# Last chunk first in a two-pass expert layer, residual in slices, gate stores from another queue

## The diff under test

Chunk 7 is taken first in the second pass. Its activations are written by the gelu straight into `wch[0]` and are neither stored nor loaded; its 4 MB of gates come in one load (`growf`), and VectorE weighs it in 16 tiles, for each of which the first group of matmuls waits by itself. The first chunk's products are copied into `hacc` instead of added; the residual comes in 32 slices of 256 KB through ScalarE's queue and is added in chunks 2 to 5. The gate stores are issued by ScalarE. The weighing of later chunks stands at other places in VectorE's order.

```diff
+    growf = sb(S, "growf", [16, 1024], BF16)
+    hsl = [sb(MN + 2 * KB * i, "hsl%d" % i, [512]) for i in range(4)]
+    chunks = [7] + list(range(7))
+    weighed_at = {(1, 2): 0, (2, 0): 1, (2, 6): 2, (3, 4): 3}
 # TensorE, second_pass
-                    if dc == 0:
+                    if c and dc == 0:
                         pe.wait_ge(w_made.sem, w_made.at((c, 3)))
-                group(("v2", c, dc, n), [...])
+                for b in range(16):
+                    if (c, dc, n) == (0, 0, 0):
+                        pe.wait_ge(w_made.sem, w_made.at((0, b)))
+                    mm = pe.matmul(psum[B.bank(key)][:, :], lhsT=wch[c % 2][:, b, n * 128:(n + 1) * 128],
+                                   rhs=vt[dc % 2][:, b, :], start=b == 0, stop=b == 15)
 # ScalarE, first_pass
+                dst = hs[eb % NHS] if eb < 112 else wch[0][:, eb - 112, :]
+                if u == 224:
+                    act.wait_ge(pack_made.sem, pack_made.at(7))
-                act.activation(out=hs[eb % NHS][:, half * 512:(half + 1) * 512], in_=psum[B.bank(key)][:, :],
+                act.activation(out=dst[:, half * 512:(half + 1) * 512], in_=psum[B.bank(key)][:, :],
+                        if j == 31:
+                            act.wait_ge(*B.emptied(("G", n, 30)))
+                            act.wait_ge(*B.emptied(key))
+                            act.dma_start(out=gate_d[:, :, n * 128:(n + 1) * 128], in_=gst[n % 2]
+                                          ).then_inc(gate_sent[n % 2].up(n), 16)
 # ScalarE, second_pass
+            for c in range(4):
+                for n in N8:
+                    residual_slice(c, n)
 # VectorE, second_pass
+            dve.wait_ge(growf_in.sem, growf_in.at("g"))
+            for b in range(16):
+                for half in range(2):
+                    dve.wait_ge(*B.emptied(("u", 2 * (112 + b) + half)))
+                w = wch[0][:, b, :]
+                dve.tensor_tensor(out=w, in0=w, in1=growf[:, b, :], op=ALU.mult).then_inc(w_made.up((0, b)))
+                if c == dc + 2:
+                    dve.wait_ge(*B.emptied(("v2", c - 1, dc, n)))
+                    dve.wait_ge(hsl_in[n % 4].sem, hsl_in[n % 4].at((dc, n)))
+                    dve.tensor_tensor(out=ha, in0=ha, in1=hsl[n % 4], op=ALU.add).then_inc(hsl_used.up((dc, n)))
+                if c == 0:
+                    dve.tensor_copy(out=ha, in_=psum[B.bank(key)][:, :]).then_inc(B.emptied(key)[0])
-                if c < 7 and n == 5:
-                    weigh(c + 1, dc)
+                if c < 7 and (dc, n) in weighed_at:
+                    weigh(c + 1, weighed_at[dc, n])
 # SyncE
-        for u in range(256):
-            ...
-            if u == 8 * WIN + 16:
-                chunk(0)
-                ...
-                sp.dma_start(out=hacc[:, 0:4, :], in_=h_d[0:512, :]...)
-            if u == 9 * WIN + 14:
-                gate_rows(0, 0)
-                sp.dma_start(out=hacc[:, 4:8, :], in_=h_d[512:1024, :]...)
+        for eb in range(112):
+            sp.wait_ge(*B.emptied(("u", 2 * eb + 1)))
+            sp.wait_ge(*B.emptied(("u", 2 * eb)))
+            sp.dma_start(out=act_d[eb], in_=hs[eb % NHS]).then_inc(act_sent[eb % NHS].up(eb), 16)
+        for n in (6, 7):
+            sp.wait_ge(gate_sent[n % 2].sem, gate_sent[n % 2].at(n))
+        sp.dma_start(out=growf, in_=gate_d[:, 112:128, :]).then_inc(growf_in.up("g"), 16)
+        for c in range(1, 8):
+            if c == 1:
+                gate_rows(1, 0)
+            chunk(c)
```

More of the change, by code:

```diff
@@ L487, in build_program @@
     u_in = [sig("u_in%d" % i, [eb for eb in range(128) if eb % NU == i], 16) for i in range(NU)]
-    act_sent = [sig("act_sent%d" % i, [eb for eb in range(128) if eb % NHS == i], 16) for i in range(NHS)]
+    act_sent = [sig("act_sent%d" % i, [eb for eb in range(112) if eb % NHS == i], 16) for i in range(NHS)]
     gate_sent = [sig("gate_sent%d" % i, [n for n in N8 if n % 2 == i], 16) for i in range(2)]
     v_in = [sig("v_in%d" % i, [(c, dc) for c in N8 for dc in range(4) if dc % 2 == i], 16) for i in range(2)]
-    wch_in = [sig("wch_in%d" % i, [c for c in N8 if c % 2 == i], 16) for i in range(2)]
-    grow_in = [sig("grow_in%d" % i, [(c, q) for c in N8 for q in range(4) if q % 2 == i], 16) for i in range(2)]
-    hacc_in = [sig("hacc_in%d" % i, ["h"], 16) for i in range(2)]
+    wch_in = [sig("wch_in%d" % i, [c for c in range(1, 8) if c % 2 == i], 16) for i in range(2)]
+    grow_in = [sig("grow_in%d" % i, [(c, q) for c in range(1, 8) for q in range(4) if q % 2 == i], 16)
+               for i in range(2)]
+    growf_in = sig("growf_in", ["g"], 16)
+    hsl_in = [sig("hsl_in%d" % i, [(c, n) for c in range(4) for n in N8 if n % 4 == i], 16) for i in range(4)]
+    hsl_used = sig("hsl_used", [(c, n) for c in range(4) for n in N8])
     out_sent = sig("out_sent", N8, 16)
@@ L525, in build_program @@
     hot_made = sig("hot_made", [(n, j) for n in N8 for j in range(32)])
-    w_made = sig("w_made", [(c, q) for c in N8 for q in range(4)])
+    w_made = sig("w_made", [(0, b) for b in range(16)] + [(c, q) for c in range(1, 8) for q in range(4)])
     fin_std = sig("fin_std", N8)
@@ L765, in second_pass @@
                     pe.wait_ge(v_in[dc % 2].sem, v_in[dc % 2].at((c, dc)))
-                    if dc == 0:
+                    if c and dc == 0:
                         pe.wait_ge(w_made.sem, w_made.at((c, 3)))
-                group(("v2", c, dc, n), [(wch[c % 2][:, b, n * 128:(n + 1) * 128], vt[dc % 2][:, b, :])
-                                        for b in range(16)])
+                key = ("v2", c, dc, n)
+                free(key)
+                for b in range(16):
[3 more added lines that the diff above has]
+                                   rhs=vt[dc % 2][:, b, :], start=b == 0, stop=b == 15)
+                mm.then_inc(B.filled(key)[0])
         pe.wait_ge(setup_done.sem, 1)
@@ L955, in first_pass @@
                 eb, half, key = u // 2, u % 2, ("u", u)
-                if half == 0 and eb >= NHS:
+                dst = hs[eb % NHS] if eb < 112 else wch[0][:, eb - 112, :]
+                if half == 0 and NHS <= eb < 112:
                     act.wait_ge(act_sent[eb % NHS].sem, act_sent[eb % NHS].at(eb - NHS))
+                if u == 224:
+                    act.wait_ge(pack_made.sem, pack_made.at(7))
                 act.wait_ge(*B.filled(key))
-                act.activation(out=hs[eb % NHS][:, half * 512:(half + 1) * 512], in_=psum[B.bank(key)][:, :],
+                act.activation(out=dst[:, half * 512:(half + 1) * 512], in_=psum[B.bank(key)][:, :],
                                func=AF.Gelu_apprx_tanh).then_inc(B.emptied(key)[0])
@@ L992, in first_pass, with residual_slice @@
                                  ).then_inc(B.emptied(key)[0])
-        def second_pass():
+                        if j == 31:
[3 more added lines that the diff above has]
+                                          ).then_inc(gate_sent[n % 2].up(n), 16)
+        def residual_slice(c, n):
+            k = c * 8 + n
+            if k >= 4:
+                act.wait_ge(hsl_used.sem, k - 3)
+            act.dma_start(out=hsl[n % 4], in_=h_d[n * 128:(n + 1) * 128, c * 512:(c + 1) * 512]
+                          ).then_inc(hsl_in[n % 4].up((c, n)), 16)
+        def second_pass():
+            for i in range(NHS):
+                act.wait_ge(act_sent[i].sem, act_sent[i].at(112 - NHS + i))
+            for c in range(4):
+                for n in N8:
+                    residual_slice(c, n)
             for n in N8:
@@ L1361, in second_pass @@
         def second_pass():
[L1362 to L1366, removed]
+            dve.wait_ge(growf_in.sem, growf_in.at("g"))
[4 more added lines that the diff above has]
+                dve.tensor_tensor(out=w, in0=w, in1=growf[:, b, :], op=ALU.mult).then_inc(w_made.up((0, b)))
             for c, dc, n in vgroups:
                 key, ha = ("v2", c, dc, n), hacc[:, n, dc * 512:(dc + 1) * 512]
+                if c == dc + 2:
+                    dve.wait_ge(*B.emptied(("v2", c - 1, dc, n)))
+                    dve.wait_ge(hsl_in[n % 4].sem, hsl_in[n % 4].at((dc, n)))
+                    dve.tensor_tensor(out=ha, in0=ha, in1=hsl[n % 4], op=ALU.add).then_inc(hsl_used.up((dc, n)))
+                    dve.wait_ge(hsl_used.sem, hsl_used.at((dc, n)))
                 dve.wait_ge(*B.filled(key))
-                if c:
+                if c == 0:
+                    dve.tensor_copy(out=ha, in_=psum[B.bank(key)][:, :]).then_inc(B.emptied(key)[0])
+                else:
                     dve.wait_ge(*B.emptied(("v2", c - 1, dc, n)))
-                dve.tensor_tensor(out=ha, in0=psum[B.bank(key)][:, :], in1=ha, op=ALU.add
-                                  ).then_inc(B.emptied(key)[0])
-                if c < 7 and n == 5:
-                    weigh(c + 1, dc)
-                if (c, dc) == (7, 3) and n:
-                    normed_out(n - 1)
```

(55 more changed lines are left out.)

## What the kernel has to compute

```python
q = (xt @ w_q).reshape(t, PEER_HEADS, 2, PEER_HALF)
sub_scores = jnp.einsum('thcd,hckd->thck', q, sub_keys)
vals, ids = lax.top_k(sub_scores, PEER_TOPK)
cand = vals[:, :, 0, :, None] + vals[:, :, 1, None, :]
top_sc, pos = lax.top_k(cand.reshape(t, PEER_HEADS, PEER_TOPK * PEER_TOPK), PEER_TOPK)
...
gate = jax.nn.softmax(top_sc, axis=-1)
...
act = jax.nn.gelu(jnp.einsum('td,tkd->tk', xb, u_tab[eb]))
return jnp.einsum('tk,tkd->td', (gb * act), v_tab[eb])
...
h = h + peer_ffn(...)
return rms_norm(h, final_norm_g)
```

## Where the time went without the edit

| | us |
|---|---|
| median of three runs (lowest, highest) | 3360.19 (3354.24, 3361.39) |
| the profiled execution, its own time | 3346.66 |
| its span on the slowest core | 3345.1 |
| TensorE busy, of the span | 2975.6 |
| TensorE busy in the first pass from 1390 to 2430 us | 923.61 of 1040 |
| TensorE busy in the second pass from 2448 to 3335 us | 886.89 of 887 |
| a gate store of 4 MB (`gate_d<-gst`), median from issue to landing | 42.1 |

### Its profile

The page is one execution under the profiler, slowest core; times in us unless marked ns, Lnnn a source line. Parts: engine busy times, 40 slices in busy tenths (PEclk is TensorE's granted clock), DMA queues, the critical chain, the costliest instruction groups (busy, mean ns, idle before and its releaser), DMA issues.

```text
span 3345.1 us, 43932 instructions; the slowest of 8 cores (3324.3 to 3345.1 us)
## 1 busy us (share of the span) xinstructions
PE 2975.6 (89%) x15480; PEld 1433.5 (43%) x15480; DVE 1445.8 (43%) x2647; ACT 939.8 (28%) x1611; POOL 161.5 (5%) x257
## 2 busy tenths in 40 slices
PE   3777799999889989998999899996879999999998
PEld 2333344444445444444444444442334444444443
DVE  2544455555445230577667766630022322232224
ACT  4555555555204341223333233321100000000002
POOL 0000000000000000000000000000000000000000
PEclk9888899999999999999999999997989999999999
DMA  8554465665884464548856887589655576547734
GB/s 183 89 90 76 61 98 85 90 103 76 145 154 67 78 152 69 111 88 144 141 112 126 141 145 130 109 169 215 168 182 139 118 176 178 143 118 173 178 77 132
DMA packets 306642, 420.77 MB, mean 126 GB/s; under 512 B 156288, under 2 KB 231040, under 8 KB 289152
## 3 DMA queue, kind: packets, MB, share of 16 engines
q0 software_dynamic: 121952, 223.36, 41.6%
q1 hardware_dynamic: 184480, 194.61, 20.6%
HBM read 557.40 MB, written 83.89 MB: 192 GB/s over the span
## 4 chain that ended last, share of the span: by engine, by line
PE 67%; DVE 9%; DMA 9%; ACT 7%; issue 5%; SPq 2%; DVEq 0%; ACTq 0%; POOL 0%; POOLq 0%
PE ps L560 63%; DMA act_d<-hs 7%; DMA wmq<-w_xqT 1%; PE ps L567 1%; PE ps L739 1%; DVE xc L1115 1%; DVE hot L1321 1%; SPq L1529 1%; ACT xna L805 1%; ACT r L891 1%; ACT L889 1%; ACT a L889 1%; PE ps L683 1%; DVE hot L1326 1%; ACT r L893 0%
## 5 line engine op out<-in xcount | busy, mean ns | idle before, releaser
L560 PE MATMUL ps<-xnT,ut 128*128 128x512 bf16 x4096 | 943.7, 386 | 40.9 <-ACT hs L959 28.0
L560 PE MATMUL ps<-vt,wch 128*128 128x512 bf16 x4096 | 886.9, 380 | 20.3 <-DVE wch L1352 20.3
L560 PEld LDWEIGHTS ps<-vt,wch 128*128 128x128 bf16 x4096 | 401.3, 98 | 505.9 <-issue 24.4
L560 PEld LDWEIGHTS ps<-xnT,ut 128*128 128x128 bf16 x4096 | 398.4, 99 | 495.5 <-issue 75.5
L560 PE MATMUL ps<-xnT,w 128*128 128x512 bf16 x2048 | 457.2, 381 | 3.5 <-ACT kTm L790 1.5
L1372 DVE TENSOR_TENSOR hacc<-ps,hacc 128x512 f32<-128x512 f32 x256 | 175.4, 691 | 571.0 <-PE ps L560 571.0
L959 ACT ACTIVATE hs<-ps 128x512 bf16<-128x512 f32 x256 | 152.5, 599 | 749.7 <-PE ps L560 578.3
L560 PEld LDWEIGHTS ps<-xnT,w 128*128 128x128 bf16 x2048 | 197.2, 98 | 242.7 <-issue 17.0
L998 ACT ACTIVATE junkv<-hacc 128x2048 bf16<-128x2048 f32 x8 | 15.3, 1908 | 890.2 <-DVE hacc L1372 890.2
L1321 DVE TENSOR_TENSOR hot<-iota,slotK 128x1024 bf16<-128x1024 bf16 x256 | 177.0, 691 | 190.9 <-PE ps L739 116.8
L560 PE MATMUL ps<-xnP,w 128*128 128x512 bf16 x768 | 200.3, 424 | 1.5 <-ACT xnP L790 1.3
(11 more groups left out here) (192 smaller groups left out, 2295.1 us busy)
## 6 DMA issues: line engine op xcount, KB each, us to landing
ut<-peer_u POOLq DMA_DIRECT2D x128, 512.0 KB, 7.5
vt<-peer_v POOLq DMA_DIRECT2D x32, 2048.0 KB, 13.5
act_d<-hs SPq DMA_DIRECT2D x128, 256.0 KB, 6.5
gate_d<-gst SPq DMA_DIRECT2D x8, 4096.0 KB, 42.1
wch<-act_d SPq DMA_DIRECT2D x8, 4096.0 KB, 29.3
grow<-gate_d SPq DMA_DIRECT2D x32, 1024.0 KB, 13.4
w<-w_ret POOLq DMA_DIRECT2D x24, 1024.0 KB, 11.7
xs<-xw SPq DMA_DIRECT2D x16, 1024.0 KB, 5.9
```

The costliest lines, as they stand in the source:

```text
L560: mm = pe.matmul(dst, lhsT=lhsT, rhs=rhs, start=i == 0, stop=i == last)
```

## Expected

TensorE, gapless in the second pass, could gain only in the first pass and at the border: 75 (store waits) + 19 (clock) + 18 (border) = 112 us, less 14, leaves 98 us saved; forecast 3262 us, range 3235 to 3308.

## On the chip

Faster: a run takes 2.5% less time than it did.

The kernel after takes 3277.76 us, median of five runs, against 3360.19 us before; the ratio is 0.9753, 95% interval 0.9739 to 0.9767, so 83 us less (78 to 88). The profiled execution of after has a span of 3276.2 us, that of before 3345.1 us. Those two differ by only 69 us, since the profiled execution of before was 13.5 us under its own median.

What follows compares the result with a forecast made beforehand.

Steps and rivals of the forecast that it cites:

- the gain of the first pass: First pass: TensorE's waits on gate staging and `hs` go, plus low clock regained, less 14 us discount; 80 us in all.
- the stores' wait as a saving: First pass: two thirds to all of TensorE's 75.2 us on gate staging (47.2) and `hs` (28.0) should go.
- the low clock: First pass: some 2.1 us of low clock for each of nine stalls, about 19 us, also saved.
- The other part of that discount, the DMA engines: 14 us taken off for stores still sharing the 16 DMA engines and for VectorE's one-hots having less slack.
- The border: Between the passes: of TensorE's 20.3 us wait for the first weighted chunk 18 go, about 2 us stay.
- The wait on `ut`: TensorE's 12.9 us wait for a `ut` load stays: both first `vt` loads go ahead and meet the last gate store.
- The second pass: TensorE ran 4096 matmuls in 886.9 us without a gap, so nothing changed there can save time.
- The way to end slower: Issuing a gate store holds ScalarE 42.1 us; eight TensorE stalls of 28 us, 3475 us; chance of any slower outcome 0.04.

## Looking back

### Why the prediction was right, and where it was off

The time forecast was 3262 us with 3235 to 3308 as the range; it is 3277.76 us. The direction and most of the places were right; one term, the gain of the first pass, was put at 80 us and measured 53.7. (Where stretches of the traces are compared, they add up to 77 us; the medians differ by 83.)

**The main cause of the outcome.** The gain is made between the last gate stores and the second pass. That stretch, from the seventh gate store to the first matmul on `vt`, took 279.0 us before and 214.4 us after: 64.6 us of the 77 us that the traces show from the first pass on. In it SyncE's queue had been loading chunk 0 and the first half of the residual, 4 MB each, ahead of stores of `hs`, so that ScalarE ran out of buffers and TensorE stood idle for 17.8 us; behind the seventh and the eighth gate store it stood another 7.2 and 10.2 us, and at the end of the stretch it waited 20.3 us for the first weighed activations. All of these, 55.5 us, are gone, and the granted clock of the stretch rose from 0.87 to 0.97, which goes with the rest. The kernel with the last chunk first and the residual in slices alone, the gate stores still in SyncE's queue, took 0.9813 of the time before, 63 of the 83 us, and 55.9 us less in this stretch. With the gate stores moved alone, the stretch became 22.9 us shorter. The two overlap, as the stall behind the eighth gate store goes with either: in the kernel with the last chunk first, no store of `hs` stands behind it any more. No run separates keeping the chunk on chip from slicing the residual.

**Where the prediction failed: the stores' wait as a saving.** It counted TensorE's 75.2 us on the gate staging and on `hs` as saved, added 19 us for the low clock after nine stalls, and took off 14 us for shared DMA engines and VectorE, 80 us in all for the first pass. The first pass became 53.7 us shorter (1099.4 to 1045.7 us from the first to the last matmul group on `ut`). The cause of the stores' wait was right: ScalarE's 171.3 us on them no longer appear. The mis-sized term is what VectorE takes back. In every period with a selection VectorE had a lag of its own at the same moment, so the wait for one-hots rose from 25.7 to 57.1 us. That leaves 43.8 of the 75.2 us, and the low clock gave back about 10 us in place of 19 (the rest of the 53.7), since stalls remained with their clock loss: after one, 15 recorded matmuls took 5.87 us, where such a group otherwise takes 3.62 us. The miss lies in the six periods from the first to the seventh gate store: TensorE had waited 40.1 us on the staging there, and the kernel gained 9.4 us (8 us in the mean of the eight cores). That VectorE is what holds TensorE there now was shown by leaving 256 multiplications of 425 ns out of it: the kernel after became 61 us faster, the kernel before 24 us, and in the six periods the same edit was worth 55 us after and 9 us before, in the mean of the eight cores. A more even order of the selection steps in the kernel after was worth 6 to 12 us only, so it is the amount of work in the stretch, not its order alone.

**The other part of that discount, the DMA engines.** It cost no time that the traces show. A gate store took 50.8 us to land (42.1 before), and while one was in flight a store of `hs` took 10.0 to 11.6 us in the median of each period and 14.2 us at most, where 5.9 to 6.4 us was the median between them; four buffers, by the prediction's estimate good for some 28 us, covered that. The Trainium skill, "DMA: Bandwidth & Descriptors", section "Queues, rings and completion order", says that a DMA engine takes the queues that have work in turns, packet by packet, while the descriptors of one queue's ring are taken in order. The trace agrees: a small store behind a gate store of the same queue took 40.68 us, and one issued during a gate store of another queue at most 14.2 us in the six periods (up to 23.0 us later, when the first loads of `vt` were under way too).

**The border.** Forecast: 18 of 20.3 us go. Measured: from the start of the last `ut` matmul to that of the first `vt` matmul it is 0.2 us after and was 20.7 us; the whole wait went. VectorE weighed the last tile about 1 us after the first `vt` group had begun, while earlier tiles kept TensorE busy.

**The wait on `ut`.** It was to stay, and did: 12.9 us before, 13.0 us after. GpSimd's timeline of after shows the order that the prediction gave as its cause, though no run moved the loads to test it:

```profile
2234.64 1.07 POOL L1460 DMA_DIRECT2D vt<-peer_v  x2
2241.46 0.54 POOL L1467 DMA_DIRECT2D ut<-peer_u  x1 [5.75 <-PE ps L568]
```

The chain of waits has that `ut` load landing 34.52 us after its issue, where 7.6 us is the median.

**The second pass.** It was to give nothing and gave 2.6 us, although VectorE has 32 additions more (21.9 us): it waits for TensorE between nearly all of them.

**The way to end slower.** A gate store might have held ScalarE while it was in flight, for 3475 us. Its issue takes 0.52 us and ScalarE goes on. What is held is the next transfer of the same queue: in the kernel before, the first store of `hs` behind each of the eight gate stores kept SyncE in its issue for 28.6 to 35.0 us, and in the kernel after no store of `hs` takes more than 0.32 us to issue. ScalarE has nothing else to issue between gate stores, so it never meets this.

### What to carry to other kernels

A wait that the profile charges to one engine is a saving only if no other releaser comes at about the same time: look in the timeline for when the next input would have been ready, and compare cores, since two causes that share one stall trade places between them (31.2 and 40.1 us on one core, 47.2 and 25.7 us on another). What the first bulk loads of the next stage do to small stores in the same queue, and what the first chunk has to wait for at the border, is worth more attention than the regular traffic: here the stretch with both gave 64.6 of 77 us, and the six regular periods 9.4. And a change that frees a hidden limit makes the next one pay: less work on VectorE was worth 24 us before this change and 61 us after it.

### What the runs showed of the hardware

A queue's large store slowed the small ones of another queue, but little beside what it does to those of its own. In the kernel after, stores of 256 KB took 10.0 to 11.6 us (medians of the six periods) while a gate store was in flight and 5.9 to 6.4 us otherwise. The median over all of them, 7.1 us against 6.5 us before, hides this. In the same queue, the first store behind a gate store took up to 41 us in the six periods before, of which 28.6 to 35.0 us was the issue, so that the issuing engine was held as well. From 1660 to 1680 us of after the mean busy share of the 16 engines was 1.18 by the trace, and TensorE was busy throughout.

Splitting the stalls of a period into small ones left most of the wait (46.2 of 57.1 us) and gave back a little clock. With stalls of 6.6 us in the periods TensorE's mean granted clock was 0.968 to 0.972 over the eight cores, with stalls of at most 2.9 us 0.972 to 0.974 over the four cores read, and with VectorE's work cut 0.976 to 0.978. In after the stretch from 1680 to 1700 us, with a stall of 6.6 us in it, has a granted clock of 0.83, so part of it ran at 1.2 GHz, and those from 1700 to 1780 us have 1.00, 2.4 GHz. The Trainium skill, "TensorE: Matmul & The Clock Gate", section "Part 1: The HAM clock gate", says that the throttled state is the default and that activity releases it; the trace agrees, with 5.87 us for the first group after the idle time and 3.62 us for those that follow.
